# Products without a reader in TensorE's pauses around the norms of a block with three residual stages and two hybrid layers

**Trace summary.** How to read it: one execution, slowest core, us unless ns; L and a number is a source line. 1 busy time by engine, 2 the same in 40 slices (tenths; PEclk the granted TensorE clock), 3 DMA queues, 4 the chain that set the end, 5 groups by cost and what they waited for, 6 DMA issues and landing times.

```text
span 1788.9 us, 21273 instructions
## 1 busy us (share of the span) xinstructions
PE 1664.9 (93%) x8408; PEld 1344.0 (75%) x8408; DVE 1085.7 (61%) x1775; ACT 700.3 (39%) x1324; POOL 16.2 (1%) x24
## 2 busy tenths in 40 slices
PE   8798898999889999999989899999979999999994
PEld 6567566878767888888868688887767778888783
DVE  5689764455758555542267577766447757775634
ACT  4322332254444322232234266644224446664411
POOL 0000000000000000000000000000000000000000
PEclk9889999999999999999999899999989999999997
DMA  5312112232211322233322222222211322222211
GB/s 207 116 49 71 59 36 81 97 106 95 83 59 59 106 94 95 96 116 106 106 71 95 71 77 79 83 71 95 94 59 60 105 85 72 71 81 76 93 48 47
DMA packets 43826, 150.65 MB, mean 84 GB/s; under 512 B 4912, under 2 KB 7088, under 8 KB 43600
## 3 DMA queue, kind: packets, MB, share of 16 engines
q1 hardware_dynamic: 37584, 134.78, 22.6%
q0 software_dynamic: 2368, 8.46, 2.2%
q10 hardware_dynamic: 3776, 6.07, 1.0%
HBM read 145.55 MB, written 3.74 MB: 83 GB/s over the span
## 4 chain that ended last, share of the span: by engine, by line
PE 79%; DVE 15%; ACT 4%; issue 1%; DMA 0%; ACTq 0%; DVEq 0%
PE bank L254 22%; PE bank L257 21%; PE bank L259 21%; PE bank L298 12%; PE bank L302 3%; DVE WL L1192 3%; DVE SC L1327 2%; DVE T L1325 1%; ACT WH L783 1%; DVE XS L1206 1%; DVE ACV L1206 1%; DVE SUMS L1224 1%; ACT PR L889 0%; ACT AH L790 0%; DVE OL L1206 0%
## 5 line engine op out<-in xcount | busy, mean ns | idle before, releaser
L254 PE MATMUL bank<-AH,WH 128*128 128x512 f32 (+1 forms) x1368 | 554.3, 405 | 31.1 <-ACT AH L790 14.1
L257 PE MATMUL bank<-AH,WL 128*128 128x512 f32 (+1 forms) x1368 | 540.3, 395 | 0.0
L259 PE MATMUL bank<-AL,WH 128*128 128x512 f32 (+1 forms) x1368 | 516.5, 395 | 0.0
L1192 DVE TENSOR_TENSOR WL<-RAW,WH 128x1024 fp32r<-128x1024 f32 x252 | 306.8, 1220 | 185.6 <-ACT WH L783 185.5
L783 ACT ACTIVATE WH<-RAW 128x1024 fp32r<-128x1024 f32 x252 | 263.9, 1051 | 184.1 <-PE bank L254 183.9
L254 PEld LDWEIGHTS bank<-AH,WH 128*128 128x128 f32 (+1 forms) x1368 | 260.1, 190 | 98.7 <-ACT AH L790 18.9
L257 PEld LDWEIGHTS bank<-AH,WL 128*128 128x128 f32 (+1 forms) x1368 | 260.5, 190 | 57.5 <-issue 3.4
L259 PEld LDWEIGHTS bank<-AL,WH 128*128 128x128 f32 (+1 forms) x1368 | 259.2, 190 | 57.8
L254 PE MATMUL bank<-OH,WH 128*128 128x512 f32 x256 | 101.2, 395 | 8.3 <-DVE TCV L1206 3.8
L257 PE MATMUL bank<-OH,WL 128*128 128x512 f32 x256 | 99.7, 390 | 0.0
L259 PE MATMUL bank<-OL,WH 128*128 128x512 f32 x256 | 94.5, 389 | 0.0
(11 more groups left out here) (261 smaller groups left out, 2134.9 us busy)
## 6 DMA issues: line engine op xcount, KB each, us to landing
RAW<-ws_dram SPq DMA_DIRECT2D x252, 512.0 KB, 3.3
A<-decay_rows POOLq DMA_DIRECT2D x16, 512.0 KB, 5.8
out_dram<-X ACTq DMA_DIRECT2D x8, 256.0 KB, 2.1
X<-x_dram SPq DMA_DIRECT2D x7, 256.0 KB, 6.9
bias_rows<-ROW ACTq DMA_DIRECT2D x8, 192.0 KB, 1.9
STRIP<-bias_rows ACTq DMA_DIRECT2D x1, 1024.0 KB, 5.4
memX<-mem_dram ACTq DMA_DIRECT2D x1, 1024.0 KB, 4.8
CON<-con_dram SPq DMA_DIRECT2D x1, 680.0 KB, 9.4
```

What stands on the lines that cost most here:

```text
L254: w = e.matmul(o, wh, hi(k), start=k == 0, stop=False, skip_group_check=True)
L257: w = e.matmul(o, wl, hi(k), start=False, stop=False, skip_group_check=True)
L259: w = e.matmul(o, wh, lo(k), start=False, stop=k == nk - 1, skip_group_check=True)
L1192: e.tensor_tensor(m.WL[:, j, :], m.RAW[:, j, :], m.WH[:, j, :].bitcast(F32), ALU.subtract).then_inc(*s["unit_split"].add(u))
```

**Timings so far.**

| | before |
|---|---|
| median of three runs | 1791.98 us (1790.21 to 1793.91) |
| profiled execution, device time | 1790.66 us |
| its span | 1788.9 us |
| mean granted TensorE clock | 0.963 |
| TensorE busy | 1664.9 us, 93% |
| VectorE busy | 1085.7 us, 61% |
| ScalarE busy | 700.3 us, 39% |
| chain of work that ended last | PE 79%, DVE 15%, ACT 4%, issue 1% |

**Reference program.**

```python
def _rmsnorm(x, g):
    xf = x.astype(jnp.float32)
    y = xf * lax.rsqrt(jnp.mean(xf * xf, axis=-1, keepdims=True) + EPS)
    return (y * g.astype(jnp.float32)).astype(x.dtype)

def first_block(x, mem, ...):
    h = _rmsnorm(x, norm_mix_pre)
    x = x + _rmsnorm(_mixer_sublayer(h, ...), norm_mix_post)
    h = _rmsnorm(x, norm_mem_pre)
    x = x + _rmsnorm(_memory_cross_attention(h, mem, ...), norm_mem_post)
    h = _rmsnorm(x, norm_ffn_pre)
    return x + _rmsnorm(_swiglu(h, w_gate_up, w_down), norm_ffn_post)

def hybrid_layer(x, ...):
    proj = jnp.einsum("bld,de->ble", x, w_in)
    ...
    out = jnp.einsum("ble,ed->bld", jnp.concatenate([attn, ssm], axis=-1), w_out)
    return layer_norm(DEEPNORM_ALPHA * x + out, ln_g, ln_b)
# second_block applies hybrid_layer twice
```

**Change tried.** A helper `keep_at_work(n)` issues n products of the 128x128 identity with the first 256 columns of the constants, in float32, into bank 5, which nobody reads before it is overwritten. It waits only until bank 5 is free. It is called in TensorE's order before the `out` group (8), before the memory-query group (14), on both sides of the `spread` after `memout` and after `down` (8 and 9), before the `spread` of each layer norm (8), and after that of the first layer (11).

```diff
+    def keep_at_work(n):
+
+        free(5)
+        for i in range(n):
+            mm(psum[5][:, 0:256], m.IDENT, m.CON[:, 0:256], True, True)
+
...
+    keep_at_work(8)
     group(A_hi, A_lo, KD, [("out", j) for j in range(4)], "copied", ("merged",))
...
+    keep_at_work(14)
     group(A_hi, A_lo, KD, [("qm", h) for h in range(4)], "scaled", ("mem",),
           between=lambda: total("mem"))
...
     total("memout")
+    keep_at_work(8)
     spread("memout", 1)
+    keep_at_work(9)
...
     total("down")
+    keep_at_work(8)
     spread("down", 1)
+    keep_at_work(9)
...
         total(("ln", L))
+        keep_at_work(8)
         spread(("ln", L), 1)
+        if L == 0:
+            keep_at_work(11)
```

**Predicted.** TensorE, busy for 93% of the span, was taken to set the pace through when it resumes after pauses and at which clock. Delays from overrun less clock gains summed to +2.8 us, forecasting 1794.8 us, between 1789.5 and 1799.

**Outcome.** The edit hardly moved the run time (+0.35%).

The kernel with the products takes 1797.43 us (median of 7, 1796.89 to 1799.08) against 1791.95 us in 7 runs of the kernel before: ratio 1.0035, 95% interval 1.0023 to 1.0047. It is slower by 5.5 us. Its profiled execution took 1799.08 us, with a span of 1797.3 us.

The account below looks back on a forecast made before the run.

Parts of the forecast that it names:

- The term that was mis-sized: Layer norms: 8 products start at half clock, take about 4.1 us; spread ends +1.0, in the first layer +1.4 net.
- The 11 products behind the first layer's spread: First layer norm: with these 11 products behind the spread, the delay becomes +1.4 us net, against +1.0 for the spread.
- The rival on the slow side: Layer norms: clock stays at half through the 8 products after each total, costing 3 us more each, 1800 us.
- What one product takes: Each 128x256 f32 product: about 0.44 us at full clock, about 0.87 at half.
- Overrun against clock in the other places: Products overrun their pauses but give back clock: before out -0.4 us, memory queries +0.7, memout -0.4, down +0.5.
- VectorE's chain: After down: it sets the end for seven of the eight k, so only the spread counts, +0.5 us.
- The way to the faster side: All pauses: at about 0.25 us a product all fit, nothing is delayed, clock gains of some 11 us remain, 1781 us.
- The chances: Whole kernel: faster by over 0.2% 0.13, within 0.52, slower 0.35.

**Why the prediction was right in its range and low in its centre.**

- **Main cause of the slowdown: the products around the layer norms.** With those three calls alone the kernel took 1797.51 us, with only the other six 1791.81 us, with all 1797.43, with none 1790.97 in the runs beside them. The loss is there, as closely as the intervals tell: 0.9989 to 1.0007 of the kernel before without those calls, 1.002 to 1.0044 with them alone.
- **The term that was mis-sized** is the one for the layer norms, which let the 8 products take about 4.1 us and each spread end 1.0 us later. That leaves half clock for only 1.2 us of them ((4.1 - 3.5) x 2), and the prediction had no row for it: I had assumed that the clock would rise soon after the total, because the total is itself work. It didn't. The 8 products took 5.5 us in the first layer and 6.1 in the second, since the clock stayed at half for 4.4 us of the first (granted 0.50 over 3.4 us, then 0.78 over 2.2) and nearly all of the second (0.54 over 6.0 us). Worked out: 6.1 us less the idle 2.04 us that they fill, less 1.0 us that the spread saves, is 3.1, and 5.5 - 2.0 - 1.0 is 2.5; the traces show +2.5 and +3.1. At full clock it would be 3.5 - 2.0 - 1.0 = +0.5. The 11 products behind the first layer's spread, forecast at +0.4, cost nothing: the work behind them is late by the 2.5 us of the spread and no more. My sum for the layer norms was +2.4; the traces show +5.6, the medians +5.5.
- **The size fits the clock.** Inside the 8 products one record starts 0.43 us behind the other while the clock is at half and 0.22 us behind it at full clock. The Trainium skill, "TensorE: Matmul & The Clock Gate", section Terms, puts the loss at about the throttled time times one less the granted ratio. Of the second layer's 6.0 us at 0.54, 5.5 were at half clock (6.0 x 0.46 / 0.5), so by that rule 5.5 x 0.5 = 2.8 us, an estimate. The trace agrees: from the first product's start to the spread's it took 6.25 us there and 3.54 behind memout's total, 2.7 more.
- **The rival on the slow side**, half clock through the 8 products behind each layer norm's total at 3 us more each and 1800 us in all, was right in kind and came about by half: of its 3 us a layer the products took 2.0 in the second layer and 1.4 in the first. The measured 1797.43 us lies midway between it and the forecast of 1794.8.
- **Half clock as the cause of the price**: at full clock the two sets of 8 products would have cost 0.5 us each, so 4.6 of the 5.6 us are the clock's. Filling most of the 9.4 us ahead of each layer norm's total with 20 more products brought the time down by 4.7 us (1792.69 us), but 3.2 of these, by the traces, came from the totals, which had run at half clock in the kernel before as well. The 8 products still took 5.0 us each time, for the clock fell again during them, and gave back 1.5 us in all.
- **What one product takes**, put at 0.44 us from four 128x256 products elsewhere, was right: 16 records, which are 8 products, in 3.61 us.
- **Overrun against clock in the other places**: the forecast was -0.4 before the out group, +0.7 before the memory queries, -0.4 around memout's spread, +0.5 around down's, and the trace shows -0.7, +0.4, -0.7, +0.5. Behind down's spread the group's first product came 1.9 us later and the work after the group only 0.5: VectorE's chain hid the rest, as the prediction had it. The clock was held at each of them (1.00 where it was 0.50), and the delay ate it: with these calls alone the ratio is 0.9998 (0.9989 to 1.0007).
- **The way to the faster side**, that all the products fit, was wrong for the counts as they stand, but right as a mechanism. With 4, 5 and 8 products, which fit at 0.44 us each, and none around the layer norms, the kernel took 1786.58 us, 4.4 us less than before. The full gain of the clock, which I put at 7.9 us for these places, did not arrive: over the ffn group VectorE has about three quarters of the chain of waits, where TensorE had 97% of it in the kernel before.
- **The chances** gave 0.52 to no change by 0.2% and 0.35 to slower; it was slower by 0.35%. The measured time fell inside the range, but only because the range reached 4 us above its centre; the term for the layer norms was less than half of what they cost.

**What to carry to other kernels.**

A filler has to reach TensorE while it still runs at full clock. In these runs, where it had already fallen to half, each filler product cost about twice as much and delayed what it was meant to speed up. Keeping TensorE busy ahead is no guarantee either, as the layer norm's total showed. Size a filler by the measured time of its product and by the pause, so that it ends before the awaited operand is there, and put none where the next instruction's wait is shorter than the filler at the clock that it will get. Then look at who feeds TensorE behind it: a gain of clock stops at the pace of that engine.

**What the runs showed of the hardware that was not expected.**

- The grant fell although TensorE was booked as busy. With 20 products in the pause before the total, the total's sixteen 128x1 records ran at 1.00, and right behind them the grant was 0.53 for 3.4 us of uninterrupted 128x256 products. A busy share near 100% in the profile is no promise of the full clock. A wait of 0.79 us lay ahead of that total; whether it or the 128x1 products had a part in the fall stays open.
- A long total at half clock did not bring the clock back: in the changed kernel TensorE was busy without a gap from 1774.22 us on, and over 1777.70 to 1783.70 the mean grant was still 0.54; only the spread at the end ran wholly at full clock.
- The clock fell around pauses of 2.2 and 3.8 us, and only after TensorE had resumed, about 1.3 us behind its first products at 375.46 and 440.33 us. With the pauses filled it did not fall there. The stretches of the kernel before, the first right before the fall:

```profile
375.40:376.90 1.50, 1.44 (x6) 1.22 (x7) 1.50 (x3) 1.50 (x5) 0.00 (x0) 0.96 0.03 11
376.90:380.00 3.10, 3.10 (x8) 2.44 (x8) 3.10 (x6) 3.10 (x7) 0.00 (x0) 0.50 0.72 223
```

- The length of a pause did not decide it alone. In the second half of the program, in code that the change does not touch, the same pair of pauses (0.72 and 1.89 us) stands near 1230 us in both kernels. Behind it the grant stayed at 1.00 in the kernel before and fell in the changed kernel, in this order:

```profile
1230.00:1234.00 4.00, 2.14 (x9) 1.80 (x10) 3.96 (x7) 2.57 (x5) 0.00 (x0) 1.00 0.00 0
...
1230.00:1234.00 4.00, 3.92 (x10) 3.11 (x11) 3.70 (x7) 3.21 (x6) 0.00 (x0) 0.57 0.26 100
```
